# Other PSUM banks for Y, state and group norm, another order of the gated groups, and moved loads in a hybrid decoder's mixer

**Trace summary.** The page is one execution under the profiler, slowest core; times in us unless marked ns, Lnnn a source line. Parts: engine busy times, 40 slices in busy tenths (PEclk is TensorE's granted clock), DMA queues, the critical chain, the costliest instruction groups (busy, mean ns, idle before and its releaser), DMA issues.

```text
span 3649.0 us, 59770 instructions; the slowest of 8 cores (3626.0 to 3649.0 us)
## 1 busy us (share of the span) xinstructions
PE 3490.2 (96%) x22207; PEld 1760.2 (48%) x22207; DVE 1728.4 (47%) x3538; ACT 1492.6 (41%) x2634; POOL 808.2 (22%) x988
## 2 busy tenths in 40 slices
PE   5999999899999999999999999998999999999998
PEld 2545445544444455554445544455444444555443
DVE  3332226758586843323223222376677776432333
ACT  4221206656565653213213112266575756431222
POOL 1110110443434340101101101024252525200000
PEclk9999999999999999999999999999999999999999
DMA  8898995676666556868746667444858564554353
GB/s 157 151 138 151 145 153 148 175 227 216 209 215 190 169 129 128 137 104 136 130 83 126 125 125 143 89 144 126 258 183 245 183 197 141 131 100 87 57 123 86
DMA packets 139493, 543.83 MB, mean 149 GB/s; under 512 B 17712, under 2 KB 19408, under 8 KB 137168
## 3 DMA queue, kind: packets, MB, share of 16 engines
q0 software_dynamic: 54560, 230.81, 39.0%
q1 hardware_dynamic: 84656, 309.20, 26.0%
HBM read 717.43 MB, written 91.05 MB: 222 GB/s over the span
## 4 chain that ended last, share of the span: by engine, by line
PE 74%; DVE 9%; ACT 8%; DMA 5%; issue 4%; POOL 1%; DVEq 0%; SPq 0%; POOLq 0%; ACTq 0%
PE psum L515 74%; DMA ws<-ffn_w_gu 4%; ACT E L512 1%; ACT Rb L512 1%; DVE n_tmp L503 1%; ACT L512 1%; DVE E L503 1%; DVE MT L494 1%; ACT y_sq L512 1%; DVE sT L494 1%; DVE psum L494 1%; ACT psum L512 1%; ACT n_tmp L512 1%; DVE yg L503 1%; DVE yg L494 1%
## 5 line engine op out<-in xcount | busy, mean ns | idle before, releaser
L515 PE MATMUL psum<-P,ws 128*128 128x512 bf16 x5120 | 1152.8, 382 | 35.9 <-DMA ws<-ffn_w_gu 17.4
L515 PE MATMUL psum<-Q,ws 128*128 128x512 bf16 x5120 | 1144.3, 381 | 21.7 <-DMA ws<-ffn_w_gu 6.8
L515 PEld LDWEIGHTS psum<-P,ws 128*128 128x128 bf16 x5120 | 494.4, 98 | 614.3 <-issue 64.2
L515 PEld LDWEIGHTS psum<-Q,ws 128*128 128x128 bf16 x5120 | 493.5, 98 | 593.0 <-issue 35.6
L494 DVE TENSOR_TENSOR hid<-f_sg,psum 128x512 bf16<-128x512 f32 (+1 forms) x440 | 266.9, 607 | 907.8 <-PE psum L515 861.9
L515 PE MATMUL psum<-hid,wdq 128*128 128x512 bf16 (+1 forms) x3520 | 651.0, 347 | 0.0
L512 ACT ACTIVATE f_sg<-psum 128x512 f32<-128x512 f32 (+1 forms) x440 | 233.3, 531 | 818.3 <-PE psum L515 818.1
L515 PEld LDWEIGHTS psum<-hid,wdq 128*128 128x128 bf16 x3520 | 314.1, 98 | 330.0 <-issue 0.4
L503 DVE SCALAR_TENSOR_TENSOR x<-psum,modT,x 128x512 f32<-128x512 f32 x192 | 143.9, 750 | 464.5 <-PE psum L515 464.4
L494 POOL TENSOR_TENSOR E<-t_ac,Rb 128x512 f32<-128x512 f32 x136 | 140.6, 1058 | 360.5 <-DVE t_de L494 334.8
L512 ACT ACTIVATE n_tmp<-x 128x512 f32<-128x512 f32 x216 | 133.6, 624 | 210.0 <-DVE x L503 176.6
(11 more groups left out here) (212 smaller groups left out, 3544.5 us busy)
## 6 DMA issues: line engine op xcount, KB each, us to landing
ws<-wscr SPq DMA_DIRECT2D x336, 512.0 KB, 4.8
ws<-ffn_w_gu POOLq DMA_DIRECT2D x176, 512.0 KB, 9.8
wdq<-ffn_w_down POOLq DMA_DIRECT2D x64, 704.0 KB, 8.3
ws<-w_ada POOLq DMA_DIRECT2D x72, 512.0 KB, 7.2
Rb<-ascr SPq DMA_DIRECT2D x64, 512.0 KB, 5.3
wscr<-w_in POOLq DMA_DIRECT2D x50, 512.0 KB, 13.2
xscr<-x SPq DMA_DIRECT2D x32, 512.0 KB, 7.8
x<-xscr SPq DMA_DIRECT2D x32, 512.0 KB, 8.5
```

What stands on the lines that cost most here:

```text
L515: self.put(self.e.matmul(out, lhsT=lhsT, rhs=rhs, start=start, stop=stop), name, key)
```

**Old kernel.**

| what | value |
|---|---|
| time, median of 3 | 3653.37 us (3651.42 to 3704.78) |
| the profiled execution's own time | 3650.56 us |
| its span, slowest core (all cores 3626.0 to 3649.0) | 3649.0 us |
| granted TensorE clock, by core | 0.991 to 0.996 |
| TensorE (PE) busy | 3490.2 us, 96% |
| VectorE (DVE) busy | 1728.4 us, 47% |
| ScalarE (ACT) busy | 1492.6 us, 41% |
| GpSimd (POOL) busy | 808.2 us, 22% |
| the chain that ended last | PE 74%, DVE 9%, ACT 8%, DMA 5%, issue 4% |

**Reference program.**

```python
z, xbc, dt, sc_b, sc_c, sc_h, g_ssd, g_sc = split(h @ w_in)
xbc = silu(causal_dwconv(xbc, buf_xbc, ssd_conv_w) + ssd_conv_b)
x, B, C = split(xbc)                    # 16 heads of 64; 4 groups of 128
# the scan, in chunks of 128 tokens
cb     = einsum('bclgn,bcsgn->bcgls', C, B)
y_diag = einsum('bcgls,bcgrls,bcsgrp->bclgrp', cb, decay, xdt)
states = einsum('bclgn,bcgrl,bclgrp->bcgrpn', B, decay_states, xdt)
s_next = chunk_decay * s + states       # carried from chunk to chunk
y_off  = einsum('bclgn,bcgrpn,bcgrl->bclgrp', C, s, exp(acum))
y      = y_diag + y_off + ssd_d * x
y_ssd  = group_rmsnorm(y * silu(z), ssd_norm, 4) @ w_out_ssd
y_sc   = (sc_b * causal_dwconv(sc_c * sc_h, buf_sc, sc_conv_w)) @ w_out_sc
x      = x + gate * ((sigmoid(g_ssd) * y_ssd + sigmoid(g_sc) * y_sc) @ w_o)
```

**Change tried.** It does these things:

- the second half of Y moves from bank 7 to bank 6; the first half of the state product stays in bank 5, its second half moves from bank 6 to bank 7; the group norm moves from bank 5 to bank 7. SMP's Y stays in bank 7 in both halves.
- `gated` no longer alternates between the two tiles of a stretch: it takes two groups of one tile, then two of the other, and in the stretch of tile 3 SMP goes first.
- SMP's x groups use banks 5 and 6 instead of 5 alone.
- SMP's copy of the sc product goes to two buffers `s_tmp` in turn.
- the squares for the next norm are placed earlier, its sum (`st`) and rstd (`rs`) at other slots.
- the load of the sample's convolution rows (`css`, `csx`) is issued from three slots ahead of the end of the FFN before, and no longer waits for that FFN's last matmul.
- `pick` has its own table for tile 0, and other times for SMP.

```diff
--- before.py
+++ after.py
@@ -57,7 +57,8 @@
 
 GROUP_US = {512: 1.73, 128: 0.45}
 HELD_US = dict(sc=(2.2, 1.4), sh=(6.9, 4.2), sb=(3.2, 2.8), gs=(3.1, 2.7), os=(1.5, 1.5), gd=(1.5, 1.2), od=(0.8, 0.8), wo=(1.5, 1.5))
-HELD_SMP_US = dict(sc=(1.4, 3.0), sh=(1.9, 2.2), sb=(4.0, 3.1), gs=(3.0, 1.7), os=(2.9, 1.0), gd=(2.5, 1.8), od=(0.9, 1.0), wo=(1.5, 1.5))
+HELD_TILE0_US = dict(sc=(1.8, 1.5), sh=(7.9, 5.4), sb=(2.2, 3.0), gs=(1.7, 2.1), os=(1.0, 1.3), gd=(1.1, 0.9), od=(0.8, 0.8), wo=(0.9, 0.8))
+HELD_SMP_US = dict(sc=(1.4, 3.0), sh=(1.9, 2.2), sb=(4.0, 3.1), gs=(0.8, 1.6), os=(0.9, 1.1), gd=(0.9, 0.9), od=(3.0, 3.0), wo=(1.5, 1.5))
 
 
 def cast_group(b):
@@ -225,12 +226,12 @@
 
         b = min(range(4), key=lambda i: self.held[i])
         self.clock = max(self.clock, self.held[b]) + GROUP_US[NT[q]]
-        self.held[b] = self.clock + (HELD_SMP_US if q == SMP else HELD_US)[kind][cc]
+        self.held[b] = self.clock + {SMP: HELD_SMP_US, 0: HELD_TILE0_US}.get(q, HELD_US)[kind][cc]
         return b
 
     def gated(self, l, k, half, gate, out, wg, wo, tl):
 
-        order = [(q, cc) for q in tl for cc in range(2)] if len(tl) == 1 else [(q, cc) for cc in range(2) for q in tl]
+        order = [(q, cc) for q in (tl if k == 0 else tl[::-1]) for cc in range(2)]
         for two in (order[:2], order[2:]):
             for q, cc in two:
                 self.group(gate, l, q, 2 * half + cc, wg, cc, self.pick(gate, q, cc))
@@ -247,7 +248,7 @@
             for cc in range(2):
                 for q in tl:
                     m = 2 * bi + cc
-                    self.group("x", l, q, m, n, cc, (5 if q == SMP else m % 4) if k == 0 else nb % 6)
+                    self.group("x", l, q, m, n, cc, ((6 if m in (1, 3) else 5) if q == SMP else m % 4) if k == 0 else nb % 6)
                     nb += 1
             if bi % 2 == 0:
                 zn = self.mix(l, k, C_Z, bi // 2)
@@ -317,9 +318,9 @@
             self.put(d0, "ssmp", l)
         nid = (1, k + 1) if k < 3 else (2, 2)
         for j, it in enumerate(self.sums(l, *nid, "pool")):
-            self.put(c0 + (25 + 2 * j) * u, *it)
-        self.put(d0 + 2 * v, "st", (l,) + nid, 5)
-        self.put(d0 + 3 * v, "rs", (l,) + nid, 5)
+            self.put(c0 + (25 + j if j < 4 else 30 + j) * u if j < 6 else d0 + j - 4, *it)
+        self.put(d0 + 4, "st", (l,) + nid, 5)
+        self.put(d0 + 5, "rs", (l,) + nid, 5)
         for j, it in enumerate(self.applies(l, *nid)):
             self.put(d0 + (14 + j if k < 3 else 8 + 2 * j), *it)
         if k < 3:
@@ -384,6 +385,7 @@
             for p in range(4):
                 self.put(f + 2 + 3 * p, "xst", l, 2, p)
                 self.put(f + 16 + 3 * p, "xst", l, 3, p)
+            self.put(e - 3, "csl", l)
             for s in self.S[d:e]:
                 if s["si"] == 0:
                     self.put(s["i"], "sq", (l, 1, 0), s["m"], "dve")
@@ -774,7 +776,8 @@
     def rb_of(c, half):
         return (2 * CN[c] + half) % 3
 
-    y4 = pb(7).rearrange("p (j f) -> p j f", j=4)
+    Y_BANK, STATE_BANK = (7, 6), (5, 7)
+    y_at = [pb(b).rearrange("p (j f) -> p j f", j=4) for b in Y_BANK]
     cbp = pb(6).rearrange("p (g f) -> p g f", g=4)
     def times_rstd_by(nid):
 
@@ -974,7 +977,8 @@
             l, k, ci = c
             src = chunk_src(c)
             st = has_state(c)
-            bank(7, "evac", (c, hb))
+            y4 = y_at[0 if ci == SMP else hb]
+            bank(7 if ci == SMP else Y_BANK[hb], "evac", (c, hb))
             pe.wait_ge("diag", l)
             js = range(4 * hb, 4 * hb + 4)
             for j in js:
@@ -998,10 +1002,10 @@
         def chunk_state(c, half):
             pe.wait_ge("btok", c)
             pe.wait_ge("xd", c)
-            bank(5 + half, "supd", (c, half))
+            bank(STATE_BANK[half], "supd", (c, half))
             for gg in range(2):
                 g = 2 * half + gg
-                pe.mm(pb(5 + half, 256, 256 * gg), Btok[:, g, :], xd[:, 4 * g:4 * g + 4, :].rearrange("p a b -> p (a b)"), True, True, *(("pst", (c, half)) if gg else ()))
+                pe.mm(pb(STATE_BANK[half], 256, 256 * gg), Btok[:, g, :], xd[:, 4 * g:4 * g + 4, :].rearrange("p a b -> p (a b)"), True, True, *(("pst", (c, half)) if gg else ()))
 
         def group_norm(b, name, key, free):
             bank(b, *free)
@@ -1081,7 +1085,7 @@
                         chunk_state(it[1], 1)
                 elif step == "g":
                     pe.wait_ge("sq", (it[1], 1))
-                    group_norm(5, "pgn", it[1], ("yn", (it[1], 1)))
+                    group_norm(7, "pgn", it[1], ("yn", (it[1], 1)))
                 elif step == "f1":
                     pe.wait_ge("sqS", it[1])
                     group_norm(4, "pgnS", it[1], ("ynS", it[1]))
@@ -1218,9 +1222,9 @@
             l, k, m, i = s["l"], s["k"], s["m"], s["i"]
             ac.wait_ge("psc", i)
             if k == SMP:
-                if m > 0:
-                    ac.wait_ge("shm", AT["sh", l, k, m - 1])
-                ac.acopy(s_tmp[0][:], pb(s["bank"], 128), "scc", i)
+                if m > 1:
+                    ac.wait_ge("shm", AT["sh", l, k, m - 2])
+                ac.acopy(s_tmp[m % 2][:], pb(s["bank"], 128), "scc", i)
             else:
                 if m >= 2:
                     ac.wait_ge("shm", AT["sh", l, k, m - 2])
@@ -1382,7 +1386,7 @@
                     chunk_cast(it[1], 1)
                     chunk_sq(it[1])
                 elif step == "g":
-                    gn_rstd(5, "pgn", "ga", it[1])
+                    gn_rstd(7, "pgn", "ga", it[1])
                 elif step == "f0":
                     l = it[1]
                     ac.wait_ge("ysz", l)
@@ -1562,7 +1566,7 @@
                     ve.wait_ge("ast", (l, 0))
                 ve.wait_ge("scc", AT["sc", l, k, m])
                 ve.wait_ge("psh", i)
-                ve.tt(pv[:, :, 2:10], seq3(s_tmp[0][:]), seq3(ps), ALU.mult, "shm", i)
+                ve.tt(pv[:, :, 2:10], seq3(s_tmp[m % 2][:]), seq3(ps), ALU.mult, "shm", i)
                 return
             ve.wait_ge("scc", AT["sc", l, k, m])
             ve.wait_ge("psh", i)
@@ -1658,14 +1662,14 @@
             js = slice(4 * half, 4 * half + 4)
             if ci == SMP:
                 ve.wait_ge("pY", (c, half))
-                ve.copy(ySacc[:, js, :], y4, "evac", (c, half))
+                ve.copy(ySacc[:, js, :], y_at[0], "evac", (c, half))
                 return
             if c in PPREV:
                 ve.wait_ge("yn", (PPREV[c], 1))
             ve.wait_ge("pY", (c, half))
-            ve.tt(yg[:, js, :], y4, sz(l)[:, js, 128 * ci:128 * ci + 128], ALU.mult, "evac", (c, half))
+            ve.tt(yg[:, js, :], y_at[half], sz(l)[:, js, 128 * ci:128 * ci + 128], ALU.mult, "evac", (c, half))
             hs = slice(8 * half, 8 * half + 8)
-            S3 = pb(5 + half).rearrange("p (a b) -> p a b", a=8)
+            S3 = pb(STATE_BANK[half]).rearrange("p (a b) -> p a b", a=8)
             if has_state(c):
                 ve.wait_ge("sdec", (c, half))
                 ve.wait_ge("pst", (c, half))
@@ -1784,7 +1788,7 @@
                     c = it[1]
                     l, k, ci = c
                     ve.wait_ge("ga", c)
-                    normed(5, yg, lambda m: sz(l)[:, m, 128 * ci:128 * ci + 128], l, "yn", lambda h: (c, h))
+                    normed(7, yg, lambda m: sz(l)[:, m, 128 * ci:128 * ci + 128], l, "yn", lambda h: (c, h))
                 elif step == "f0":
                     l = it[1]
                     ve.wait_ge("sadd0", (l, NS - 1))
@@ -2033,12 +2037,13 @@
             elif kind == "p" and i in (24, 36):
                 sp.wait_ge("pu", i)
                 x_in((i - 24) // 12)
-            elif kind == "mb":
-                l = s["l"]
+            for it in s["bg"]:
+                if it[0] != "csl":
+                    continue
+                l = it[1]
                 for p in range(4):
                     for k in (2, 3):
                         sp.wait_ge("xst%d%d" % (k % 2, p), (l, k))
-                sp.wait_ge("pd", i - 1)
                 X = EXT[l]
                 sp.dma(X["css"][:], css_in[l], "csxl", (l, "css"))
                 sp.dma(X["csx"][:], csx_in[l], "csxl", l)
```

**Outcome.** About level: a run takes 0.34% more time than it did.

The changed kernel takes 3666.39 us (median of 6 runs) and is slightly slower: its ratio to the kernel before is 1.0034, 95% interval 1.0023 to 1.0045, which is 12.4 us of 3653. In some executions the cores of one die, or a few of them, are granted a lower clock and take longer, so the ratios leave the slow executions out, and where a mean span is given for several executions it is of those in which every core was granted 0.989 or more.

The account below looks back on a forecast made before the run. TensorE, busy for 96% of the span, was taken to bound the kernel. Savings of 18 + 6 + 4 + 5 + 4 + 7 + 3 = 47 us, less 12 us, left 35: 3653 - 35 = 3618 us, between 3598 and 3645 us.

Parts of the forecast that it names:

- the change acts in the mixers: Whole kernel: the change was said to act in the mixers, whose share of TensorE's idle time and slow matmuls is small.
- the wait for the gated norm: Tile 3's output product, order turned: less waiting for the gated norm, about 7 us saved in two layers.
- the gates' waits: Tile 0's p_sg waits, 8.9 and 6.9 us, may fall or be replaced by new ones; 3 us counted as saved.
- the one called surest: Group norm sums moved to bank 7: TensorE's wait for ScalarE's Btok copy, 18.2 us in 12 waits, should vanish.
- 6 us of slow matmuls: Behind the group norm waits: eight matmuls cost about 1.2 us more; five such cases estimated, 6 us saved.
- the 47 us counted: Sum of all predicted savings, 18 + 6 + 4 + 5 + 4 + 7 + 3 us, before 12 us were taken off.
- 4 us from loading the convolution rows earlier: Earlier load of the sample's convolution rows: takes the ySacc wait, some 4 of 5.3 us.
- The yg wait: Second half of Y no longer waits for the first half's read-out: 4.1 us saved.
- the 7.8 us for s_tmp: Alternating the s_tmp buffers takes perhaps 5 of the 7.8 us put down to it.
- Some of the gain came back at other engines: TensorE arrives earlier at what DVE and POOL deliver (MT, Cp, merged rows): 12 us taken off the savings.
- The way to the other side: Paired short sample groups and busier banks 6, 7: 2 us waits, 1.5 us slow matmuls, most of 24 places; about 3670 us.

**Why the prediction was wrong.**

I had predicted 3618 us (3598 to 3645), 35 us faster. The kernel came out 12.4 us slower.

**The main cause.** One part of the change gains and three lose, and the losses are larger. Against the kernel before, each time with one part undone or alone:

| kernel | ratio to the kernel before | mean span, over that of the kernel before |
|---|---|---|
| the change | 1.0034 | +11.4 us |
| the bank moves of Y, state product and group norm alone | 0.9969 | -9.8 us |
| the change, with the old order of the gated groups and the old bank tables | 1.0001 | +0.6 us |
| the change, with the old order in tile 3's gates alone | 1.0006 | +4.8 us |
| the change, with the convolution rows loaded where they were | 1.0017 (0.9997 to 1.0037) | +2.6 us |
| the change, with squares, sum and rstd of the next norm where they were | 1.0026 | +8.7 us |

The kernel before was timed beside each of them; for the first row its 19 executions beside four of the others are taken (3637.2 us; its one profile beside the change has 3637.0).

The bank moves gain about 11 us. The new order of the gated groups with its bank tables costs the most, 11 to 12 us, of which 7 to 10 us by the order in tile 3 alone. The earlier load costs nearly as much, 7 to 9 us, and that arises in the first FFN. The earlier sum costs some 3 us, which is not clear of noise. Some 22 us lost and 10 to 11 us gained come to about the 12.4 us measured. I had said that the change acts in the mixers; in the profiled executions 8.8 of the 13.9 us lost arose ahead of the first of them.

**Why the order costs in tile 3.** I had said that the wait for the gated norm would shorten, worth about 7 us, and that the gates' waits would fall. The wait for the norm did shorten, by 3.9 us over P and Q. In tile 0 the gates' waits fell a little, from 7.9 to 6.9 us per layer, and they did so with the old order too. In tile 3 they grew from nothing to 5.2 us per layer. Two small sample groups in a row leave TensorE in 1.06 us, two gates and two outputs together in 2 us, where the alternating order put 1.9 us of large matmuls between any two of them. Then TensorE wants banks whose readers ScalarE has not reached. ScalarE in that stretch, after the change:

```profile
1311.83 0.28 ACT L514 ACTIVATE p_sg<-psum 128x128 f32<-128x128 f32 x1
1314.03 0.81 ACT L514 ACTIVATE Q<-n_tmp,modT 128x512 bf16<-128x512 f32 x1 [1.92 <-POOL n_tmp L496]
1314.75 0.25 ACT L514 ACTIVATE p_sg<-psum 128x128 f32<-128x128 f32 x1
```

The second gate's matmuls had ended at 1311.7; its 0.25 us of work on ScalarE came 3 us later, behind a Q that waited for GpSimd. TensorE stood idle 0.86 us for it, up to 1315.15, and for the like 2.05 us up to 1301.08, 0.85 up to 1323.12, 0.49 up to 1325.50 and 0.86 up to 1333.48. Tile 3's gate stretch took 39.7 us before (1301.95 to 1341.63) and 42.9 us after (1297.53 to 1340.39) on this core; 1.80 us of the latter are the wait for the next norm's sum. The sample's x then came later too, and the FFN behind each mixer waited 1.3 us for it. The Trainium skill's page "PSUM — Partial Sum Buffer", section "Engine vs sequencer instructions", calls the queues of ScalarE, VectorE and GpSimdE strict FIFO; these lines agree.

**The largest step of the prediction that failed** is the one called surest: that the group norm's wait of 18.2 us should vanish with the bank, with 6 us of slow matmuls. It stayed at 18.3 us, and at 18.4 us with the bank moves alone, because the squares of yg, which the sums need as well, end only about 0.5 us before the Btok copy that the profile names. That is 24 of the 47 us counted. The slow matmuls stayed too: behind the 3.50 us of idle the granted clock is 0.59 for 4 us, so mostly the 1.2 GHz level, and eight matmuls take 3.58 instead of 1.89 us. It is seen in these two windows, ahead of the idle time and behind it (columns: length; busy of PE, PEld, DVE, ACT, POOL; granted clock; DMA share; GB/s):

```profile
1228.00:1233.00 5.00, 4.93 (x50) 3.00 (x49) 4.93 (x10) 1.36 (x3) 3.61 (x4) 1.00 0.83 274
1237.00:1241.00 4.00, 3.75 (x16) 1.65 (x17) 1.16 (x2) 3.94 (x7) 0.00 (x0) 0.59 0.01 4
```

**A part that I gave no price.** The next norm's sum comes earlier, and I did not ask whether its input would be there. It waits for GpSimd's last addition:

```profile
1122.36 1.26 POOL L496 TENSOR_TENSOR n_acc<-n_acc,n_tmp 128x512 f32<-128x512 f32 x1
1123.85 1.16 POOL L496 TENSOR_TENSOR m<-m,p_c 128x512 bf16<-128x512 bf16 x1 [0.23 <-DVE p_c L505]
1124.97 1.27 POOL L496 TENSOR_TENSOR n_sq<-n_acc,n_tmp 128x512 bf16<-128x512 f32 x1
```

TensorE's sum stands at 1126.39, 1.62 us idle before it; 12.8 us in all. With squares and sum put back, that wait goes but others grow by about half as much: some 3 us won by the ratios and by the mean spans, not clear of noise.

**The load.** I had expected 4 us from loading the convolution rows earlier, and it cost 7 to 9 us. Without the wait for the last FFN matmul the queue of SyncE issued them some 80 us earlier in the first layer, at 489.8 instead of 570.0. And since that queue goes in order, what stood behind them came early too, which I had not seen: the states of the samples (s0A, 512 KB), at 490.6 instead of 570.5, and a write-back of weights (512 KB), at 505.9 instead of 571.0. SyncE after the change:

```profile
489.37 0.33 SPq L529 DMA_DIRECT2D css<-css_in  x1
489.75 0.77 SPq L529 DMA_DIRECT2D csx<-csx_in  x1
490.57 0.78 SPq L529 DMA_DIRECT2D s0A<-s0A_in  x1
505.87 0.33 SPq L529 DMA_DIRECT2D wscr<-ws  x1
```

That is a stretch in which the DMA engines are full (shares of 1.02 to 1.15 from 500 to 530 us). The row load took 29.5 us to land, the five loads of down weights 14.3 us in the median instead of 8.8, and TensorE waited for these, on this core 0.69 and 4.64 us, 5.9 us in the mean of the cores:

```profile
541.87 4.91 PE L517 MATMUL psum<-hid,wdq 128*128 128x512 bf16 x22 [0.69 <-DMA wdq<-ffn_w_down]
551.42 11.34 PE L517 MATMUL psum<-hid,wdq 128*128 128x512 bf16 x44 [4.64 <-DMA wdq<-ffn_w_down]
562.60 0.38 PE L517 MATMUL psum<-n_sq,ones_b 128*128 128x512 bf16 x1
562.81 9.66 PE L517 MATMUL psum<-hid,wdq 128*128 128x512 bf16 x44
```

Behind the 4.64 us the 44 matmuls of a group took 11.34 instead of 9.66 us (granted clock 0.83 from 550 to 560 us), so a wait costs more than its own length. The Trainium skill's "Trainium Kernel Development and Optimization", section "Key Constraints", says that DMAs of the SP, ACT and POOL queues run on the same 16 engines and interleave; the run agrees, since the rows go through SyncE's queue and the weights through GpSimd's, and with the load put back the weights' wait falls to 0.4 us. And the 4 us for ySacc that I had credited to the load stayed won with the load put back (0.4 us of wait). They were not won by the bank moves alone (4.1 us). What is left is the second bank for the sample's x groups, which was not tried alone.

**What was right.** The yg wait went (4.9 us), ySacc went (4.5 us), though by another part. Of the 7.8 us for s_tmp only 1.2 us went, where I had said 5, and not by the second buffer, since with the old order and tables the wait is 7.8 us again; p_c came with 0.9 us. Some of the gain came back at other engines, as I had allowed for. The way to the other side that I had named, short sample groups in pairs that bring new waits, is part of what happened. Its time, 3670 us, lies near the measured 3666, but not for the price that I gave it, a wait of 2 us and 1.5 us of slow matmuls in most of 24 places: the gates' waits grew by 8.3 us in all. The rest of the miss is the group norm's wait that stayed, the load, and the new wait for the next norm's sum, so that the nearness of the two times is luck.

**What to carry to other kernels.**

Before a wait is priced as won, look up in the engine timelines what else the same instruction needs and when that is ready; the releaser that the profile names may be only half a microsecond later than the next one. In a schedule where several in-order engines feed one, moving a sum or a small group earlier or later changes who stands behind whom: price each moved item by when its input is ready and by what it is put in front of. A wait in a queue that goes in order holds back all that stands behind it: before it is taken out, look at what else will be issued early, and at what is urgent on the DMA engines then.

**What the runs showed of the hardware that I had not expected.**

Idle time of 2.05 us on TensorE did not always bring slow matmuls: the group at 1301.53 took 1.89 us for eight, with a granted clock of 1.00 from 1301 to 1305 us. The 3.50 us at 1237.25 did bring them (3.58 us, granted clock 0.59), and 2.00 us in the kernel before, at 1306.28, did too (3.27 us, granted clock 0.57 from 1306.3 to 1310.3 us).

Moving the norm of three chunks in each tile by one group cost 43 us by the ratios. On cores 0 to 3 of the profiled executions, where the median granted clock is 0.993 with and without the move, the mean span grew by 40 us: 23 us are idle time of TensorE, and 17 us are longer busy time (3475 to 3492 us). What made the matmuls longer there stays open.
